# MLP down projection: three blocks of seven half-size products in place of twelve of the sixteen groups of each layer

**Profile.** One profiled execution on the slowest core, in us unless ns is written; L12 is line 12 of the kernel. 1 busy time (PEld: TensorE's weight loads), 2 busy tenths in 40 slices (PEclk: granted clock), 3 DMA queues, 4 the chain that ended last, 5 costly groups with the idle time before them and its releaser, 6 DMA issues. The chain is left out here.

```text
span 2625.3 us, 36963 instructions
## 1 busy us (share of the span) xinstructions
PE 2559.6 (97%) x11929; PEld 2141.8 (82%) x11929; DVE 1748.6 (67%) x3103; ACT 927.7 (35%) x1732; POOL 341.4 (13%) x667
## 2 busy tenths in 40 slices
PE   8999999999999999999999988999989999999999
PEld 6888888888788888888888877888977888888887
DVE  6545454454576876667766778878878666676665
ACT  6232332222311544442111155555564444311112
POOL 2102011020000300000000054444440000000000
PEclk9999999999999999999999999999999999999999
DMA  6012120121333242344233311001023332533332
GB/s 206 29 49 73 49 65 24 49 72 38 132 106 98 102 152 98 110 166 145 97 96 96 96 31 41 18 25 40 17 86 120 116 115 97 204 97 97 98 98 83
DMA packets 161730, 231.68 MB, mean 88 GB/s; under 512 B 21681, under 2 KB 103889, under 8 KB 161618
## 3 DMA queue, kind: packets, MB, share of 16 engines
q1 hardware_dynamic: 159314, 226.10, 26.7%
q10 hardware_dynamic: 2304, 4.20, 0.4%
HBM read 171.53 MB, written 58.73 MB: 88 GB/s over the span
## 5 line engine op out<-in xcount | busy, mean ns | idle before, releaser
L682 DVE TENSOR_TENSOR xT<-ps,xT 128x512 f32<-128x512 f32 x704 | 482.5, 689 | 266.1 <-PE ps L505 265.7
L503 PE MATMUL ps<-aT_hi,wd_hi 128*128 128x512 f32 x1408 | 552.7, 393 | 4.1 <-DVE wd_lo L453 4.1
L505 PE MATMUL ps<-aT_hi,wd_lo 128*128 128x512 f32 x1408 | 549.2, 390 | 0.0
L504 PE MATMUL ps<-aT_lo,wd_hi 128*128 128x512 f32 x1408 | 549.1, 390 | 0.0
L503 PE MATMUL ps<-bh,uw_hi 128*128 128x512 f32 x880 | 343.4, 390 | 5.6 <-DVE xn L880 2.5
L504 PE MATMUL ps<-bl,uw_hi 128*128 128x512 f32 x880 | 343.1, 390 | 0.0
L505 PE MATMUL ps<-bh,uw_lo 128*128 128x512 f32 x880 | 342.9, 390 | 0.0
L503 PEld LDWEIGHTS ps<-aT_hi,wd_hi 128*128 128x128 f32 x1408 | 265.1, 188 | 57.9 <-issue 4.5
L505 PEld LDWEIGHTS ps<-aT_hi,wd_lo 128*128 128x128 f32 x1408 | 264.9, 188 | 55.5
L504 PEld LDWEIGHTS ps<-aT_lo,wd_hi 128*128 128x128 f32 x1408 | 265.2, 188 | 54.0
L446 ACT ACTIVATE aT_hi<-raw 128x1024 fp32r<-128x1024 f32 x80 | 80.6, 1052 | 595.9 <-PE ps L505 582.3
(11 more groups left out here) (288 smaller groups left out, 4716.2 us busy)
## 6 DMA issues: line engine op xcount, KB each, us to landing
raw<-in_w_up SPq DMA_DIRECT2D x64, 512.0 KB, 5.5
raw<-in_w_down SPq DMA_DIRECT2D x64, 512.0 KB, 3.6
raw<-a_dram SPq DMA_DIRECT2D x64, 512.0 KB, 3.3
raw<-in_ret_w_in SPq DMA_DIRECT2D x48, 512.0 KB, 5.1
a_dram<-upost SPq DMA_DIRECT2D x64, 256.0 KB, 2.1
a_dram<-xn SPq DMA_DIRECT2D x64, 256.0 KB, 2.0
xT<-x_dram SPq DMA_DIRECT2D x24, 512.0 KB, 6.0
y_dram<-xn SPq DMA_DIRECT2D x32, 256.0 KB, 2.3
```

What stands on the lines that cost most here:

```text
L503: pe.matmul(bank, ah, bh, start=(begin and i == 0), stop=False, skip_group_check=not begin)
L504: pe.matmul(bank, ah, bl, start=False, stop=False, skip_group_check=not begin)
L505: last = pe.matmul(bank, al, bh, start=False, stop=(i == len(pairs) - 1), skip_group_check=not begin)
L682: dve.tensor_tensor(xT[:, k, cols], ps[:, banks[m % len(banks)], :], xT[:, k, cols], ALU.add).then_inc(x_add, 1)
```

**Starting point.**

| | before |
|---|---|
| median of 3 runs | 2626.74 us |
| profiled execution | 2626.96 us |
| its span | 2625.3 us |
| TensorE (PE) busy | 2559.6 us (97%), 11929 matmuls |
| weight loads (PEld) busy | 2141.8 us (82%) |
| VectorE (DVE) busy | 1748.6 us (67%) |
| ScalarE (ACT) busy | 927.7 us (35%) |
| GpSimd (POOL) busy | 341.4 us (13%) |
| DMA | 88 GB/s over the span |
| granted clock, mean | 0.994 |

**Computes.**

```python
def squared_relu_mlp(h, w_up, w_down):
    return jnp.square(jax.nn.relu(h @ w_up)) @ w_down

def reference(x, ...):
    for i in range(DEPTH):
        h = rmsnorm(x, norm_mix[i])
        ...   # layer 0: retention, layer 1: sliding-window attention
        x = x + y.astype(x.dtype)
        h = rmsnorm(x, norm_mlp[i])
        x = x + squared_relu_mlp(h, w_up[i], w_down[i]).astype(x.dtype)
    return x
```

**Patch.** Groups 0, 1, 14 and 15 of each layer stay. The twelve between them become three blocks of 1024 rows of the contraction. A block is a product of two 1024x1024 matrices; each is cut into four quarters of 512x512, and the four quarters of the result come from seven products of sums and differences of quarters (Winograd's form). Side A is `w_down`, side B the activations. A product is 4 tiles of 128x512 by four row blocks, 48 matmuls. GpSimd forms the eight sums of a block, each by one instruction of 128x2048. ScalarE rounds each operand and VectorE takes the rest, also by one instruction of 128x2048 each (`PARTS = 1`). Operands are double buffered. Some results are kept in a PSUM bank, have the next product accumulated on them, and are added to `xT` again. Some semaphores are merged elsewhere in the kernel to make room for the new ones; the order of that work is unchanged.

```diff
+BLOCKS = 3
+PARTS = 1
+POOL_SIDES = "AB"
+DN = MLP_GROUPS - 4 * BLOCKS
+PRODUCTS = 7 * BLOCKS
...
+        op_hi, op_lo = {}, {}
+        for i in range(2):
+            with place(32 * i) as z:
+                for side in "AB":
+                    op_hi[side, i] = sb(f"op{side}_hi{i}", [P, 4, HALF], F32R, z)
+                    op_lo[side, i] = sb(f"op{side}_lo{i}", [P, 4, HALF], F32R, z)
+        blk = {}
+        for kb, names in ((64, ("B11", "B21")), (112, ("B12", "B22", "AV", "BV")), (146, ("A11", "A12", "A21", "A22"))):
+            with place(kb) as z:
+                for name in names:
+                    blk[name] = sb(f"blk{name}", [P, 4, HALF], F32, z)
...
-            if not (isinstance(g, int) and g < 2) and j == 0:
+            if g == 2 and j == 0:
+                act.wait_ge(op_mm, 4 * product_at(layer, PRODUCTS - 1))
+            if g == 2 and j == 2:
+                act.wait_ge(op_lo_s, 2 * PARTS * product_at(layer, PRODUCTS))
+            if g > 2 and j == 0:
                 act.wait_ge(down_mm, TILES * (DG_D[layer] + g - 1))
...
+                if g == 2 and m < 4:
+                    pe.wait_ge(op_add, 4 * product_at(layer, PRODUCTS - 2) + m + 1)
...
+        def sum_value(layer, n, v, h):
+            return 4 * PARTS * (BLOCKS * layer + n // 7) + PARTS * (v - 1) + h + 1
+        def lo_value(layer, n, h, side):
+            return 2 * PARTS * product_at(layer, n) + 2 * h + "AB".index(side) + 1
+        FACTOR = {"A": ("A11", "A12", "AV", "AV", "A21", "A12", "A22"),
+                  "B": ("B11", "B21", "BV", "BV", "B12", "B22", "B21")}
+        SUM_OF = {"A": (0, 0, 1, 2, 3, 4, 0), "B": (0, 0, 1, 2, 3, 0, 4)}
+        ON_FIRST = (0, 3, 4, 6)
+        RESULT = ((0, 0), (0, 0), (1, 1), (0, 1), (1, 1), (0, 1), (1, 0))
+        BEHIND = (2, 2, 1, 3, 1, 3, 2)
+        def piece_of(h):
+            return slice(4 // PARTS * h, 4 // PARTS * (h + 1))
+        def part(name, h):
+            return blk[name][:, piece_of(h), :]
+        def op_bank(n, m):
+            first = n % 7 in ON_FIRST
+            return (4 if first == (n // 7 % 2 == 0) else 0) + m
+        def blk_load(sp, layer, b, name):
+            side, i, j = name[0], int(name[1]) - 1, int(name[2]) - 1
+            wd = w_down[layer].rearrange("(k p) n -> p k n", p=P)
+            k = 4 + 8 * b + 4 * (j if side == "A" else i)
+            c = HALF * (i if side == "A" else j)
+            apart(sp)
+            sp.dma_start(blk[name][:], (wd if side == "A" else a_k)[:, k:k + 4, c:c + HALF]).then_inc(blk_in[name], 16)
+        def blk_arrived(eng, layer, n, name):
+            eng.wait_ge(blk_in[name], 32 * (BLOCKS * layer + n // 7 + 1))
+        def op_hi_act(act, layer, n, h, side):
+            if (h, side) == (0, "A"):
+                if n == 1:
+                    act.wait_ge(down_mm, TILES * (DG_D[layer] + 1))
+                if n > 1:
+                    act.wait_ge(op_mm, 4 * product_at(layer, n - 1))
+            name, v = FACTOR[side][n % 7], SUM_OF[side][n % 7]
+            if v:
+                act.wait_ge(blk_sum[side], sum_value(layer, n, v, h))
+            else:
+                blk_arrived(act, layer, n, name)
+            act.activation(op_hi[side, (n + 1) % 2][:, piece_of(h), :], part(name, h), ACT.Copy).then_inc(op_hi_s, 1)
+        def op_lo_dve(dve, layer, n, h, side):
+            dve.wait_ge(op_hi_s, lo_value(layer, n, h, side))
+            dst, hi = (t[side, (n + 1) % 2][:, piece_of(h), :] for t in (op_lo, op_hi))
+            dve.tensor_tensor(dst, part(FACTOR[side][n % 7], h), hi.bitcast(F32), ALU.subtract).then_inc(op_lo_s, 1)
+        OP_PIECES = [(h, side) for h in range(PARTS) for side in "AB"]
+        def op_add_dve(dve, layer, n, m):
+            i, j = RESULT[n % 7]
+            dst = xT[:, 4 * i + m, j * HALF:(j + 1) * HALF]
+            dve.wait_ge(op_mm, 4 * product_at(layer, n) + m + 1)
+            earlier = [b for b in range(n) if RESULT[b % 7] == (i, j)]
+            if earlier:
+                dve.wait_ge(op_add, 4 * product_at(layer, earlier[-1]) + m + 1)
+            else:
+                dve.wait_ge(x_add, TILES * (DG_D[layer] + 2))
+            dve.tensor_tensor(dst, ps[:, op_bank(n, m), :], dst, ALU.add).then_inc(op_add, 1)
+        def op_pe(pe, layer, n):
+            pe.wait_ge(op_lo_s, 2 * PARTS * product_at(layer, n + 1))
+            for m in range(4):
+                if n == 1:
+                    pe.wait_ge(x_add, TILES * (DG_D[layer] + 2) - 3 + m)
+                elif n > 1:
+                    pe.wait_ge(op_add, 4 * product_at(layer, n - BEHIND[n % 7]) + m + 1)
+                i, c = (n + 1) % 2, slice(m * P, (m + 1) * P)
+                product(pe, ps[:, op_bank(n, m), :],
+                        [(op_hi["A", i][:, k, c], op_lo["A", i][:, k, c], op_hi["B", i][:, k, :], op_lo["B", i][:, k, :])
+                         for k in range(4)], begin=n % 7 < 3).then_inc(op_mm, 1)
+        TERMS = {("A", 1): ("AV", "A21", "A22", ALU.add), ("A", 2): ("AV", "AV", "A11", ALU.subtract),
+                 ("A", 3): ("A21", "A11", "A21", ALU.subtract), ("A", 4): ("A12", "A12", "AV", ALU.subtract),
+                 ("B", 1): ("BV", "B12", "B11", ALU.subtract), ("B", 2): ("BV", "B22", "BV", ALU.subtract),
+                 ("B", 3): ("B12", "B22", "B12", ALU.subtract), ("B", 4): ("B21", "B21", "BV", ALU.subtract)}
+        def blk_one(eng, layer, b, side, v, h):
+            n0 = 7 * b
+            dst, x, y, op = TERMS[side, v]
+            for name in (x, y):
+                if name[1] != "V":
+                    blk_arrived(eng, layer, n0, name)
+            if v == 1 and b:
+                eng.wait_ge(op_lo_s, lo_value(layer, n0 - 4, h, side))
+                eng.wait_ge(blk_sum[side], sum_value(layer, n0 - 7, 4, h))
+            elif v == 1:
+                eng.wait_ge(down_mm, TILES * (DG_D[layer] + 2))
+            else:
+                eng.wait_ge(blk_sum[side], sum_value(layer, n0, 2 if v == 4 else 1, h))
+            if v == 2:
+                eng.wait_ge(op_lo_s, lo_value(layer, n0 + 2, h, side))
+            if v == 4:
+                eng.wait_ge(op_lo_s, lo_value(layer, n0 + 1, h, side))
+            eng.tensor_tensor(part(dst, h), part(x, h), part(y, h), op).then_inc(blk_sum[side], 1)
+        def down_pool(pool, layer):
+            for b in range(BLOCKS):
+                for v in (1, 2, 3, 4):
+                    for h in range(PARTS):
+                        for side in POOL_SIDES:
+                            blk_one(pool, layer, b, side, v, h)
         def down_pe(pe, layer, tile_done):
             dn_pe(pe, layer, 0, 2)
-            with pe.Fori(0, MLP_GROUPS // 2 - 1) as gg:
-                dn_pe(pe, layer, 2 * gg + 1, 1)
-                dn_pe(pe, layer, 2 * gg + 2, 2)
+            dn_pe(pe, layer, 1, 1)
+            for n in range(PRODUCTS):
+                op_pe(pe, layer, n)
+            dn_pe(pe, layer, 2, 2)
             dn_pe(pe, layer, D_LAST, 1, tile_done, range(TILES if tile_done else FILLED))
         def down_act(act, layer, after):
             for j in range(4):
                 dn_hi_act(act, layer, 1, j, 1)
             after()
-            with act.Fori(1, MLP_GROUPS // 2) as gg:
-                for b in range(2):
-                    for j in range(4):
-                        dn_hi_act(act, layer, 2 * gg + b, j, D_BUF[b])
-
-        def dn_dve(dve, layer, g, b):
+            for n in range(PRODUCTS):
+                for h, side in OP_PIECES:
+                    op_hi_act(act, layer, n, h, side)
+            for g in (2, 3):
+                for j in range(4):
+                    dn_hi_act(act, layer, g, j, D_BUF[g % 2])
+        def dn_dve(dve, layer, g, work):
             for m in range(TILES):
-                if isinstance(g, int) and g == 0 and m < KT:
+                if g == 0 and m < KT:
                     dve.wait_ge(x_in_s[m], 16 * (3 + layer))
+                if g == 2 and m == 0:
+                    dve.wait_ge(op_add, 4 * product_at(layer, PRODUCTS))
                 add(dve, DG_D[layer] + g, m)
-                if isinstance(g, int) and g == 0:
-                    if m in (5, 7, 9, 11):
-                        dn_lo_dve(dve, layer, 1, (m - 5) // 2, b)
-                elif m % 4 == 0:
-                    dn_lo_dve(dve, layer, g + 1, m // 4, b)
+                if m in work:
+                    work[m]()
         def down_dve(dve, layer, last_adds):
-            dn_dve(dve, layer, 0, 1)
-            with dve.Fori(0, MLP_GROUPS // 2 - 1) as gg:
-                dn_dve(dve, layer, 2 * gg + 1, 2)
-                dn_dve(dve, layer, 2 * gg + 2, 1)
+            low = lambda g, j: lambda: dn_lo_dve(dve, layer, g, j, D_BUF[g % 2])
+            op_low = lambda n, i: lambda: op_lo_dve(dve, layer, n, *OP_PIECES[i])
+            dn_dve(dve, layer, 0, {5 + 2 * j: low(1, j) for j in range(4)})
+            dn_dve(dve, layer, 1, {6 + 2 * i: op_low(0, i) for i in range(2 * PARTS)})
```

(101 more changed lines are left out.)

**Forecast.** TensorE was taken to bound both down stages: 2626.7 us less 65 us for 288 removed matmuls gives 2561.7, plus 4 us for stalls and entries, forecast as 2566 us, range 2559 to 2590.

**Outcome.** Change in run time: -0.45%.

The changed kernel takes 2611.59 us, median of 5 runs (2610.63 to 2617.82), against 2622.96 us (2622.53 to 2627.08) before: ratio 0.9955, 95% interval 0.9943 to 0.9967. That is 11.4 us less, where 65 us had been forecast on removed matmuls alone. The spans of the profiled executions differ by 14.9 us (2625.3 and 2610.4).

A forecast was written before the change was run, and what follows sets the result against it.

The forecast's parts named there:

- the pace and the matmuls removed: Down stages: TensorE's pace is 0.226 us a matmul; 288 fewer matmuls in two layers save 65 us, all on the path.
- VectorE has two subtractions of 128x2048 ... 2.3 us each ... the operands are ready about 8 us into the product: VectorE per product: 7.3 us with four sums of 0.69 us; operands ready about 8 us into the 10.8 us product before.
- I add 4 us for such stalls and for the two entries: Blocks' down stages: 4 us added for the two entries and stalls like the fifth product's, up to 1 us.
- the way to slower: GpSimd's wide sums take 9 us or more from contention; each block loses over 11 us, about 2635 us; slower 0.04.
- 2 to 3 us of slack: Each product of 10.8 us: operands ready about 8 us into the product before, so 2 to 3 us stay free.
- the loads: Down stages: loads keep their bytes; 98 GB/s went at a DMA share of 0.32, so there is room.

**Why the prediction was wrong: a subtraction costed alone ran beside GpSimd.**

The forecast was 2566 us, range 2559 to 2590; measured were 2611.6, against 2623.0 before. The kernel did get faster, as forecast, but by 0.45% instead of over 2%.

- **Right: the pace and the matmuls removed.** The change takes out 288 matmuls at 0.226 us, 65 us, and TensorE bounds the stage. With the eight sums of a block moved to VectorE, arithmetic whole, the kernel took 0.9779 of the time before, 58 us less.
- **Wrong, the step that failed: "VectorE has two subtractions of 128x2048 ... 2.3 us each ... the operands are ready about 8 us into the product".** Alone the subtraction did take 2.28 us. Beside a GpSimd sum it took up to 6.1 us (6.4 at most), and a sum that let a subtraction go first 6.65 us in place of 4.6. A product whose two subtractions both meet a sum took 13.25 us instead of 10.9: two turns of a sum and a subtraction, 2 x (4.6 + 2.05) = 13.3. The price had been taken from rows in which GpSimd was idle. This is the main cause: with the GpSimd sums cut to 16 columns the subtractions were all 2.28 us and the kernel took 2571.9 us; with full sums that nobody waited for or read it took 2612.0 us, the same as with them in use.
- **It is exclusion, not late sums and not shared bandwidth.** With each sum cut into four, the subtraction fell from 6.1 to 2.7 us, and all but one of 192 short sums took either about 1.3 us or about 3.35, 2.06 more, a subtraction's 2.28 less 0.2. The Trainium skill says so: "SBUF — State Buffer", section "Who interferes with whom", has a VectorE instruction with two SBUF inputs contend with a GpSimd instruction that reads SBUF for one read interface, and calls it an exclusive lock. The traces agree: 2.28 to 6.1 us for two SBUF inputs, while additions with one input in PSUM stayed at 673 to 692 ns beside the same GpSimd work. With the sums cut in four the kernel took 2609.1 us all the same: the sums themselves became late, 7.1 us each, and the roundings waited for them.
- **Mis-sized: "I add 4 us for such stalls and for the two entries".** TensorE waited 34.9 us. In each layer 7.6 to 7.8 us of it stood at the second product. About 3.9 us of those came from a shared semaphore, which made a quarter that had arrived wait for one loaded late (they stay when the sums are narrowed, and when VectorE does them); the rest of them, and all later waits, are the exclusion.
- **Missed: the clock.** Behind the two long waits and behind five of the seven waits of 2.0 to 2.4 us the granted clock fell to its lower level, 1.2 GHz, for a while. The first row is a stretch behind a wait of 2.03 us, with a granted clock of 0.50; the second one behind a wait of 2.37 us, where it stayed at 1.00 (window, length, busy us and instructions of TensorE, its weight loads, VectorE, ScalarE and GpSimd, granted clock, DMA share, GB/s):

```profile
1292.00:1294.00 2.00, 2.00 (x5) 1.61 (x6) 2.00 (x4) 1.63 (x1) 2.00 (x1) 0.50 0.36 43
2428.00:2430.00 2.00, 2.00 (x11) 1.64 (x10) 2.00 (x2) 0.00 (x0) 2.00 (x1) 1.00 0.56 218
```

  Over the span the mean clock fell from 0.994 to 0.989. An estimate of its cost is 2610.4 x 0.011 - 2625.3 x 0.006 = 13 us (rounded clocks, so to a few us). The sum is 65 - 34.9 - 13 = 17 us, against 14.9 us between the two spans.
- **Half right: the way to slower.** It named contention between the two engines, but put the damage on the wrong one: sums of 9 us, so that they come late. The sums never passed 6.7 us in the changed kernel; it was VectorE's subtraction that grew to 2.7 times its time, with 2 to 3 us of slack to take it.
- **Not the loads, but for the one behind the shared semaphore.** In the slowed stretches the DMA share was 0.25 to 0.27, lower than before, and with the same loads and VectorE doing the sums the kernel took 2568.3 us.

Neither of the two reorderings that were tried took the waits away. The load semaphores were paired otherwise, so that the second product started on time; two sums then began 0.6 us ahead of a subtraction instead of behind it, made the next block's first product 3.9 us late, and the kernel took 2628.7 us, as slow as before the change. With that pairing, another order of the sums, expected to bring 12 to 20 us, brought 3.4, within the uncertainty.

**What to carry to other kernels.**

Work moved to GpSimd is not free for VectorE when both read SBUF: cost each VectorE instruction with two SBUF inputs at its own time plus the rest of the GpSimd instruction that it meets, and ask whether the slack holds that. Here VectorE with 8 more instructions of 2.28 us in a block was 43 us faster than with GpSimd doing them (2568 against 2612 us, by ratio 0.9779 against 0.9955, 46 us). Cutting the GpSimd instructions short relieves VectorE (6.1 to 2.7 us) but makes GpSimd's own chain longer (4.6 to 7.1 us a sum), and here that used up the gain (2609 us). Whether it pays where GpSimd's results are not wanted soon was not tried.

**What the runs showed of the hardware that was not expected.**

- The time for which an instruction is shut out stands inside its own duration, not as idle time before it. The same 2875 VectorE instructions were busy for 1679.1 us beside sums of 16 columns and for 1815.1 us beside full ones. The waits of the stalled subtractions named ScalarE or nothing, never GpSimd; the minimum and maximum of one shape (2.28 and 6.1 us) and the timeline of both engines show it.
- The outcome hangs on which engine starts first, by fractions of a microsecond: the same GpSimd sum cost nothing when it began 0.5 us behind a subtraction (at 1320.83, behind one that began at 1320.35), and 3.9 us, with the next sum, when it began 0.6 us ahead of one.
- GpSimd's 128x2048 sum took 4.6 us alone, less than the 6.0 us scaled from 128x512, and VectorE's took 2.28 us. The Trainium skill, "GPSIMD Engine Reference", section 3.1 "Elementwise — side-by-side cycle accounting", states 4497 and 2293 ns for these; the traces agree when the other engine is still.
- Of TensorE's seven waits of 2.0 to 2.4 us in these stages, five were followed by a stretch at the lower clock and two (2.37 and 2.05 us) were not.
